# Rounded products in half of the second input projection, and two query tiles to an attention step

## The diff under test

In each panel the slices 4 to 7 are computed as three products of parts rounded to TensorE's short float32 form (high times high, high times rest, rest times high); slices 0 to 3 stay plain. ScalarE rounds the weights' high parts into a ring of four, GpSimd subtracts them for the rests. Both tiles now go through a slice together, so both are evacuated at the panel's end, and what TensorE does beside the first tile now comes after slice 3. ScalarE's order of evacuations, roundings and roots is new. VectorE does 20 of 28 half steps of the modulation before the gate product and 8 behind it. In the attention over rows, a step had one query tile and both branches (128 keys twice, then 256 twice); now it has one branch and both query tiles (128 and 256 keys).

```diff
@@ -1024,7 +1024,7 @@
                         if s >= SB:
                             pe.wait_ge(maxed, 2 * (s - SB) + 2)
                         for x in range(2):
-                            last = nc.tensor.matmul(s_bank[s % SB][:, x * S:x * S + w["nk"]], w["qT"][x], w["kT"][x],
+                            last = nc.tensor.matmul(s_bank[s % SB][:, x * S:x * S + w["nk"][x]], w["qT"][x], w["kT"][x],
                                                     start=True, stop=True)
                         last.then_inc(scored, 1)
                     if 0 <= s - TURN < N:
...
@@ -1035,10 +1035,9 @@
                             pe.wait_ge(exped, 2 * j + 2)
                         if j >= 2:
                             pe.wait_ge(pt_ready, j - 1)
-                        tiles = w["nk"] // P
                         for x in range(rows(w)):
-                            for k in range(tiles):
-                                c = (x * tiles + k) * P
+                            for k in range(w["nk"][x] // P):
+                                c = (x * w["nk"][0] // P + k) * P
                                 last = nc.tensor.transpose(banks[2 + j % 2][:, c:c + P], slot(j, x)[:, k * P:(k + 1) * P],
                                                            ident[:, :])
                         last.then_inc(turned, 1)
@@ -1047,10 +1046,11 @@
                         pe.wait_ge(pt_ready, j + 1)
                         if j >= 2:
                             pe.wait_ge(out_done, outs_by[j - 2])
-                        tiles = w["nk"] // P
                         for x in range(rows(w)):
+                            tiles = w["nk"][x] // P
                             for k in range(tiles):
-                                last = nc.tensor.matmul(banks[4 + j % 2][:, x * HD:(x + 1) * HD], pt_sb[j % 2][:, x * tiles + k, :],
+                                last = nc.tensor.matmul(banks[4 + j % 2][:, x * HD:(x + 1) * HD],
+                                                        pt_sb[j % 2][:, x * w["nk"][0] // P + k, :],
                                                         w["v"][x][k], start=(k == 0), stop=(k == tiles - 1))
                         last.then_inc(pv_done, 1)
 
...
@@ -2046,6 +2046,16 @@
     RAW2 = zone("cmp_raw_twice", [P, NT, 2, D_GROUPS, 2, HD])
     room = zone("square_room", [P, 1536])
     K_SLC, K_WIN, M_Q = 2304, 2560, 3352
+    PLAIN = KD // 2
+    SPLIT = KD - PLAIN
+    SRC_HIGH = nc.alloc_sbuf_tensor_at("odd_src_high", [P, SPLIT, S], F32R, offset=RINGS + PLAIN * S * 4)
+    mix_at = odd_mix_end - NT * MIX * 4
+    SRC_LOW = nc.alloc_sbuf_tensor_at("odd_src_low", [P, SPLIT, S], F32R, offset=mix_at)
+    HIGH_RING = [nc.alloc_sbuf_tensor_at(f"odd_w_high{i}", [P, 512], F32R, offset=mix_at + SPLIT * S * 4 + i * 2048)
+                 for i in range(3)]
+    HIGH_RING.append(zone("odd_w_high3", [P, 512], F32R))
+    LOW_SLOTS = [nc.alloc_sbuf_tensor_at(f"odd_w_low{i}", [P, SLOT // 4], F32R, offset=o)
+                 for i, o in enumerate((PANELS, PANELS + SLOT, WORK_END - SLOT))]
     dq = lambda h: DQT[:, 2 * (h % 4) + h // 4, :]
 
     def odd_input():
@@ -2068,7 +2078,30 @@
                 "k_copied", "m_turned", "k_cmp_turned", "conv_done", "conv_turned"))
         squared, mean_done, root_done, normed = (
             [sem(f"odd_{x}{b}") for b in range(2)] for x in ("squared", "means", "roots", "normed"))
-        turned_act, turned_dve, _, turn_ahead, turn_behind = turned_rows(odd_rows, [(HT, C("l1_norm", 0, 8), None)])
+        rows_turned, src_plain_act, src_plain_dve, src_high, src_low, w_high, w_low, used = (
+            sem(f"odd_{x}") for x in ("rows_turned", "src_plain_act", "src_plain_dve", "src_high", "src_low", "w_high", "w_low",
+                                      "w_used"))
+        norm_gain = lambda k: C("l1_norm", k)
+        turned_bank = lambda k: banks[4 + k % 4][:, 0:S]
+
+        def slice_of(i, k):
+            n = ODD_PANELS[i][1]
+            return slots[ps[i] % 3][:, k * n:(k + 1) * n]
+
+        def low_of(i, k):
+            n = ODD_PANELS[i][1]
+            return LOW_SLOTS[ps[i] % 3][:, k * n:(k + 1) * n]
+
+        def high_of(i, k):
+            return HIGH_RING[(i * SPLIT + k - PLAIN) % 4][:, 0:ODD_PANELS[i][1]]
+
+        def wait_high_used(eng, q):
+            i, k = divmod(q, SPLIT)
+            if k == SPLIT - 1:
+                eng.wait_ge(acc_ready, group(2 * i + 1) + 1)
+            else:
+                eng.wait_ge(used, i * (SPLIT - 1) + k + 1)
+
         flat = lambda a, w: P1[:, :, a:a + w]
         heads = lambda a, w: P1[:, :, a:a + w].rearrange("p t (g d) -> p t g d", d=HD)
         rows_of = [(1536, 512, dg[:, 0, :], 0, 0), (K_SLC, P, dg[:, 1, :], 1024, 16), (K_WIN, P, dg[:, 1, :], 1280, 20)]
@@ -2158,22 +2191,46 @@
                                                            ident[:, :])
                             last.then_inc(conv_turned, 1)
 
+                def turn(k):
+                    if k >= 4:
+                        pe.wait_ge(src_plain_act if k % 2 else src_plain_dve, (k - 4) // 2 + 1)
+                    for t in range(NT):
+                        last = nc.tensor.transpose(banks[4 + k % 4][:, t * P:(t + 1) * P], odd_rows[:, t, k * P:(k + 1) * P],
+                                                   ident[:, :])
+                    last.then_inc(rows_turned, 1)
+
+                for k in range(3):
+                    turn(k)
                 for i, p in enumerate(ps):
                     n = ODD_PANELS[i][1]
-                    w = slots[p % 3][:, 0:KD * n].rearrange("p (k n) -> p k n", k=KD)
                     wait_panel(pe, p)
-                    for t in range(NT):
-                        j = 2 * i + t
-                        wait_acc_free(pe, group(j))
-                        for k in range(KD):
-                            if j == 0:
-                                turn_ahead(pe, k)
-                            last = nc.tensor.matmul(acc_bank(group(j))[:, 0:n], HT[:, k, t * P:(t + 1) * P], w[:, k, :],
-                                                    start=(k == 0), stop=(k == KD - 1))
-                            if j == 0:
-                                turn_behind(pe, k)
-                        last.then_inc(acc_ready, 1)
-                        beside(j)
+                    wait_acc_free(pe, group(2 * i))
+                    wait_acc_free(pe, group(2 * i + 1))
+                    for k in range(KD):
+                        if k < PLAIN:
+                            if i == 0:
+                                pe.wait_ge(src_plain_act if k % 2 else src_plain_dve, k // 2 + 1)
+                            products = ((HT[:, k, :], slice_of(i, k)),)
+                        else:
+                            if i == 0:
+                                pe.wait_ge(src_low, k - PLAIN + 1)
+                            pe.wait_ge(w_low, i * SPLIT + k - PLAIN + 1)
+                            high, low = high_of(i, k), low_of(i, k)
+                            xh, xl = SRC_HIGH[:, k - PLAIN, :], SRC_LOW[:, k - PLAIN, :]
+                            products = ((xh, high), (xh, low), (xl, high))
+                        for t in range(NT):
+                            for x, (lhs, w) in enumerate(products):
+                                last = nc.tensor.matmul(acc_bank(group(2 * i + t))[:, 0:n], lhs[:, t * P:(t + 1) * P], w,
+                                                        start=(k == 0), stop=(k == KD - 1 and x == 2))
+                            if k == KD - 1:
+                                last.then_inc(acc_ready, 1)
+                        if PLAIN <= k < KD - 1:
+                            last.then_inc(used, 1)
+                        if i == 0 and k + 3 < KD:
+                            turn(k + 3)
+                        if k == PLAIN - 1:
+                            beside(2 * i)
+                    beside(2 * i + 1)
 
             @block.scalar
             def _(act):
@@ -2201,15 +2258,38 @@
                     act.wait_ge(mean_done[b], 1)
                     nc.scalar.activation(ss[:, 1, cols], ss[:, 0, cols], ACT.Sqrt).then_inc(root_done[b], 1)
 
-                turned_act(act)
-                evac(0, 1, 2, 3, 4)
+                def round_w(i, lo, hi):
+                    for x in range(lo, hi):
+                        q = i * SPLIT + x
+                        if x == 0:
+                            wait_panel(act, ps[i])
+                        if q >= 4:
+                            wait_high_used(act, q - 4)
+                        nc.scalar.activation(high_of(i, PLAIN + x), slice_of(i, PLAIN + x), ACT.Copy).then_inc(w_high, 1)
+
+                for k in range(KD):
+                    if k < PLAIN and k % 2 == 0:
+                        continue
+                    act.wait_ge(rows_turned, k + 1)
+                    if k < PLAIN:
```

(107 more changed lines are left out.)

## The computation

```python
def odd_layer(x, mem_n, pos, norm_g, w_in, c_conv_w, c_conv_b, c_norm, d_qnorm, d_knorm,
              cmp_pos_k, cmp_w1_k, cmp_w2_k, cmp_pos_v, cmp_w1_v, cmp_w2_v,
              m_wkv, m_qnorm, m_knorm, w_out):
    Bz, S, _ = x.shape                                  # 1, 256, 1024
    h = rms_norm(x, norm_g)
    c_a, c_b, c_g, d_q, d_kv, d_bg, d_g, m_q, m_g = split_cols(h @ w_in, ODD_SPLITS)
    y_c = conformer_conv(c_a, c_b, c_conv_w, c_conv_b, c_norm) * jax.nn.silu(c_g)
    kv = d_kv.reshape(Bz, S, 6, D_KV_GROUPS, HEAD_DIM)
    gates = jax.nn.sigmoid(d_bg.reshape(Bz, S, D_HEADS, 3))
    y_d = nsa(d_q.reshape(Bz, S, D_HEADS, HEAD_DIM), kv, gates, pos, d_qnorm, d_knorm,
              cmp_pos_k, cmp_w1_k, cmp_w2_k, cmp_pos_v, cmp_w1_v, cmp_w2_v) * jax.nn.silu(d_g)
    y_m = memory_attention(m_q, mem_n, m_wkv, m_qnorm, m_knorm) * jax.nn.silu(m_g)
    return x + jnp.concatenate([y_c, y_d, y_m], axis=-1) @ w_out

def conformer_conv(a, b, conv_w, conv_b, norm_g):
    h = a * jax.nn.sigmoid(b)
    hp = jnp.pad(h, ((0, 0), (C_KERNEL - 1, 0), (0, 0)))
    y = lax.conv_general_dilated(hp, conv_w[:, None, :], window_strides=(1,), padding='VALID',
                                 dimension_numbers=('NWC', 'WIO', 'NWC'),
                                 feature_group_count=C_WIDTH) + conv_b
    return jax.nn.silu(rms_norm(y, norm_g))
```

## Where the time went without the edit

| | |
|---|---|
| time, median of three | 2407.1 us (2406.67 to 2408.31) |
| profiled execution: its time, its span | 2406.08 us, 2404.8 us |
| TensorE busy | 2330.3 us, 97% |
| VectorE busy | 1856.5 us, 77% |
| ScalarE busy | 1149.7 us, 48% |
| GpSimd busy | 178.3 us, 7% |
| the projection's products in the trace (L2171) | 224.8 to 340.8 us |
| the attention of this layer | 347 to 388 us |
| TensorE busy, 240 to 330 us | 90.0 of 90 us |
| TensorE busy, 345 to 388 us | 40.34 of 43 us |
| one GpSimd subtraction-sized operation, 128x512 (L3610) | 1641 ns |

### One profiled run, no edit

One profiled execution on the slowest core, in us unless ns is written; L12 is line 12 of the kernel. 1 busy time (PEld: TensorE's weight loads), 2 busy tenths in 40 slices (PEclk: granted clock), 3 DMA queues, 4 the chain that ended last, 5 costly groups with the idle time before them and its releaser, 6 DMA issues. The chain is left out here.

```text
span 2404.8 us, 36868 instructions
## 1 busy us (share of the span) xinstructions
PE 2330.3 (97%) x11673; PEld 1907.1 (79%) x11673; DVE 1856.5 (77%) x4221; ACT 1149.7 (48%) x1992; POOL 178.3 (7%) x204
## 2 busy tenths in 40 slices
PE   7989999999999999999999999999999999999997
PEld 5766467868887888888888867788788888888886
DVE  5677776778997788888888855699877777777776
ACT  5674247332385544444444436317744444444443
POOL 1000000001470000000000000026400000000000
PEclk9999999999999999999999999999999999999999
DMA  7534740572214677776676741411255555555553
GB/s 258 192 108 149 241 162 36 193 271 80 88 37 167 247 258 248 252 257 251 250 260 253 253 172 71 149 49 58 89 193 191 192 192 192 190 189 188 188 190 135
DMA packets 144610, 429.28 MB, mean 179 GB/s; under 512 B 15230, under 2 KB 21374, under 8 KB 144510
## 3 DMA queue, kind: packets, MB, share of 16 engines
q1 hardware_dynamic: 144510, 428.08, 50.7%
HBM read 426.99 MB, written 1.05 MB: 178 GB/s over the span
## 5 line engine op out<-in xcount | busy, mean ns | idle before, releaser
L3500 PE MATMUL bank<-v_parts,weighted_high 128*128 128x512 f32 x1936 | 524.4, 392 | 0.5 <-DVE weighted_low L3646 0.5
L3486 PE MATMUL bank<-h_t_parts,u_t_high 128*128 128x512 f32 x1792 | 442.7, 389 | 0.2 <-DVE u_t_low L3621 0.2
L3500 PEld LDWEIGHTS bank<-v_parts,weighted_high 128*128 128x128 f32 x1936 | 348.1, 189 | 65.7 <-issue 2.6
L3486 PEld LDWEIGHTS bank<-h_t_parts,u_t_high 128*128 128x128 f32 x1792 | 336.3, 188 | 70.4 <-DVE u_t_low L3621 0.7
L3568 ACT ACTIVATE u_t_high<-u_ring 128x1024 fp32r<-128x1024 f32 x224 | 237.8, 1061 | 173.7 <-DMA u_ring<-in_peer_u 168.6
L3587 ACT ACTIVATE activated<-activated 128x256 f32<-128x256 f32 x224 | 93.9, 419 | 468.6 <-DVE activated L3634 468.6
L3621 DVE TENSOR_TENSOR u_t_low<-u_ring,u_t_high 128x1024 fp32r<-128x1024 f32 x224 | 273.8, 1222 | 36.0 <-ACT u_t_high L3568 28.5
L3500 PE MATMUL bank<-v_parts,weighted_low 128*128 128x512 f32 x968 | 299.0, 390 | 0.0
L3628 DVE TENSOR_TENSOR v_parts<-v_ring,v_parts 128x1024 fp32r<-128x1024 f32 x240 | 291.9, 1216 | 4.0 <-ACT v_parts L3575 4.0
L3575 ACT ACTIVATE v_parts<-v_ring 128x1024 fp32r<-128x1024 f32 x240 | 252.9, 1054 | 55.7 <-PE bank L3500 54.9
L3489 PEld LDWEIGHTS bank<-h_t_parts,u_t_low 128*128 128x128 f32 x1792 | 244.5, 190 | 17.4
(11 more groups left out here) (601 smaller groups left out, 3473.0 us busy)
## 6 DMA issues: line engine op xcount, KB each, us to landing
v_ring<-in_peer_v SPq DMA_DIRECT2D x242, 512.0 KB, 3.4
u_ring<-in_peer_u SPq DMA_DIRECT2D x224, 512.0 KB, 4.6
panel<-in_l_w_in SPq DMA_DIRECT2D x15, 2048.0 KB, 8.3
late_tiles<-in_ada_w SPq DMA_DIRECT2D x54, 512.0 KB, 4.3
mod_ring<-in_ada_w SPq DMA_DIRECT2D x42, 512.0 KB, 4.8
panel<-in_peer_w_q SPq DMA_DIRECT2D x8, 2048.0 KB, 7.8
early_u<-in_peer_u SPq DMA_DIRECT2D x22, 512.0 KB, 3.5
panel<-in_l_w_out SPq DMA_DIRECT2D x4, 2560.0 KB, 8.9
```

The costliest lines, as they stand in the source:

```text
L3486: nc.tensor.matmul(banks[2 + k][:, :], UTH[:, k, j, :], H2[:, j, :, :].rearrange("p a s -> p (a s)"), start=(j == 0), stop=False, skip_gro ...
L3500: last = nc.tensor.matmul(banks[4 + 2 * t + half][:, :], w[:, t * P:(t + 1) * P], v[k][:, half * 512:(half + 1) * 512], start=opens and n ...
```

## A guess before measuring

TensorE, busy almost throughout, and VectorE's convolution were taken to bound the second input projection. Sum: 2407.1 + 4 (projection stage ending later) - 2 (attention) = about 2409 us, range 2402 to 2417.

## Timing with the edit

The edit cost 0.58% of the run time.

| | before | after |
|---|---|---|
| time, median | 2407.57 us (2406.67 to 2408.31) | 2420.84 us (2418.24 to 2423.04) |
| span of the profiled execution | 2404.8 us | 2417.0 us |
| TensorE busy | 2330.3 us | 2324.8 us |
| VectorE busy | 1856.5 us | 1882.6 us |
| GpSimd busy | 178.3 us | 228.0 us |

The ratio after to before is 1.0058, with a 95% interval of 1.0046 to 1.0069: 13.3 us slower, outside the range that was given. (The median before is of four executions here, of three in the first table.) TensorE did have less work. VectorE did 26 us more, though the change adds to it only four operations of 0.48 us and takes two of that length away.

A forecast was written before the change was run, and what follows sets the result against it.

The forecast's parts named there:

- TensorE's gain: Second input projection: rounded products save 0.38 us per slice, about 10.6 us; only about 2 us can reach the end.
- The late fourth panel: Projection: load issued behind the last modulation tiles, about 261 instead of 256.4; panel near 271, TensorE idles 6 us.
- The step that failed: End of VectorE's convolution: root at 312.5 plus 32.9 us unbroken work gives 345.4 against 339.0; stage about 4 us later.
- ScalarE's first square root: Projection's end: root behind both evacuations of the sixth panel, at about 312.5 instead of just before 306.07.
- fit beside a 12.3 us panel: Projection: GpSimd's four subtractions, 1.64 us each, fit within the time of one panel.
- a term of its own that was mis-sized: Projection: panels four to six end near 309 instead of 310.
- The sentence on the slower side: Clearly slower, about 2418, if GpSimd's subtraction takes twice its time beside the convolution (13 us per panel) or TensorE's clock falls.
- Waits that the forecast had right in kind: VectorE's chain held back by later modulation tiles, fourth panel near 271 and root at about 312.5; stage about 4 us later.
- The clock: TensorE's clock may fall after the idle stretch before the fourth panel; then about 2418 us.
- The attention: Attention steps: same work in equal portions instead of light and heavy ones, 2 us given back.

## Review

### Why the prediction was wrong

The measured time was 2420.8 us, against a forecast of 2409 with a range up to 2417.

**The main cause** of the slower time is that GpSimd's 32 subtractions, put beside VectorE's work to relieve it, slow that work, and VectorE's convolution is the chain that sets the end of the projection. In VectorE's timeline a modulation tile takes 2.17 us beside GpSimd and 1.22 alone, and the first 52 operations of the convolution 30.11 us instead of 22.17. Such subtractions added to the kernel before, on a spare tile that nothing waits for, made it 7.8 us slower by themselves (2414.16 against 2406.34 us). Cutting them to eight columns in the changed kernel, which leaves out the rests of the weights but no product, brought 2420.8 down to 2415.8 us. Putting back an earlier order in two places as well (all modulation tiles ahead of the gate product, ScalarE's square root ahead of the sixth panel's evacuations) brought it to 2409.4.

The Trainium skill, "SBUF — State Buffer", section "Who interferes with whom", has this as a rule: a VectorE instruction with two inputs in SBUF contends with a GpSimd instruction that reads SBUF, because they share a read interface, and that interface is an exclusive lock. The trace agrees that the two slow each other: where GpSimd subtracts almost without a pause, six of eight VectorE operations of 1.22 us take 2.17 to 2.20 (the others 1.65 and 2.07), and GpSimd's subtraction, 1.27 us with VectorE idle, takes 2.1 (8.39 us for four). Both run at one pace, 2.1 to 2.2 us for a pair, a little less than the 2.5 us of the two one after the other. The traces show the slowing on both sides, not the interface.

**TensorE's gain was priced rightly and was worthless.** The forecast had 0.38 us less per slice, 12.3 us for a panel instead of 13.9; the trace has 12.3 (239.09 to 251.44). It also had the gain limited by VectorE's chain, which ended only 2 us ahead of TensorE's last turning. That was so: TensorE finished its last panel at 341.7 us and then waited 10.3 us for VectorE.

**The late fourth panel** was foreseen, but not how late: issued at about 261 and there near 271, with an idle stretch of 6 us. It was issued at 264.4 and TensorE started on it at 273.4, after 8.5 us. Slowed modulation tiles are not the reason: with the subtractions cut to eight columns and the tiles at their old 1.22 us, the load was issued at 263.0, and TensorE waited 8.9 us and started at 274.1. With the load issued earlier and full subtractions that wait vanished and the time stayed at 2421.5 us; but the convolution then started 5.5 us later, so this does not price the load alone. In which way the queue of loads makes the panel late is not shown.

**The step that failed** was the end of VectorE's chain: the forecast had ScalarE's first square root (the root, for the norms of queries and keys) at 312.5 and 32.9 us of unbroken work behind it, so 345.4; it ended at 353.3. VectorE's work was taken at its times of before, with GpSimd judged only by whether it keeps up with TensorE ("fit beside a 12.3 us panel"). It did keep up: TensorE waited for it once, 0.7 us. What was put at nothing is what it takes from VectorE: 13.6 us on the convolution and 3.8 on the additions of positions beside it. Of the 7.9 us by which the end was missed, 4.0 lie behind the root, where four subtractions made the 32.9 us into 36.9. The other 3.9 lie ahead of it, where two delays ended almost together: slowed VectorE came to the root at 315.7, and the root was there at 316.4. The second of these is a term of its own that was mis-sized: the sixth panel ended at 313.1 instead of 309, as the fourth came 2.4 us later than forecast and its first half lost 1.8 us to a lower clock. With the subtractions cut to eight columns the root still came at 317.1, and the chain ended at 350.1.

The sentence on the slower side asked whether GpSimd would run at twice its time, and so looked at the wrong one of the two engines: beside the convolution a subtraction took 1.43 us, less than the 1.64 forecast. That its price, 2418, lies near the measured time is luck.

**Waits that the forecast had right in kind** were hidden by this. With the slowing removed, VectorE waited 10.2, 2.4 and 3.6 us, 16.2 in all, for what the late panels and the root bring, and the kernel was still 9.4 us slower than before (2415.75 against 2406.34 us). With the two places of the order put back too, the kernel was 2.4 us slower than before. So the order was a real second cause, worth about 6 us where the first is gone and nothing measurable where it is there (2422.5 us with the order put back and full subtractions).

**The clock.** The forecast feared a lower clock after the idle stretch ahead of the fourth panel, as part of the slower side. It came: the first half of that panel took 8.80 us instead of 7.03, with 0.50 granted from 273 to 276 us. A second stretch was not foreseen. After its wait for VectorE TensorE ran at a granted clock of 0.50 from 345 to 360 us, its 1.2 GHz level, where it had 1.00 before, and the first 32 products of the attention took 6.55 us instead of 3.81, 2.7 more. It goes with the wait: with subtractions added to the kernel before, TensorE waited 4.2 us there and these products took 5.83, and with the new attention steps alone it did not wait and they took 3.81. Some is given back behind the attention, where TensorE had been at the low clock before the change (0.50 from 395 to 400 us): from its first turning there to the first products of rounded parts it took 8.7 us before and 7.4 after. The new attention steps alone gave 7.4 too, so this gain may be theirs.

**The attention** was given 2 us back. The new steps alone measured 1.2 us (ratio 0.9995, interval 0.9985 to 1.0005), which cannot be told from none.

Still open: the convolution had other stretches beside GpSimd than in the kernel with added subtractions, so the share of each VectorE operation was not measured one by one; what an earlier load of the fourth panel gives once the slowing is gone; and what the projection gives with the subtractions on another engine wasn't tried.

### What to carry to other kernels

GpSimd is not a free helper where VectorE is busy with operations of two operands: price an operation moved to GpSimd by what it takes from VectorE (here 17 us of stretching in a chain of 77 us, from twenty subtractions that took GpSimd 26 us, about 1 us for each of 512 columns), and first ask which engine's chain sets the end, since here only about 2 of TensorE's 10 us were ever to be had. When a change brings two delays that run side by side, removing either one shows less than it costs; remove both, and each alone, before saying what either costs.

### What the runs showed that I had not expected

Where GpSimd subtracted almost without a pause, most VectorE operations of 128x1024 took 2.17 to 2.20 us instead of 1.22, and GpSimd's 128x512 went from 1.27 us to about 2.1. GpSimd's filling of a tile with zeros, an operation without an input, slowed neither: its 128x2048 took 1.81 us as before, and the VectorE operations beside it 1.21 to 1.23. Thirty-two subtractions, 1.35 us each in the mean, that nobody waits for cost a whole kernel 7.8 us. With subtractions of eight columns, 0.20 and 0.24 us at the median in two kernels, the convolution's groups had their times of before to 0.01 us, and the eight additions took 0.1 us more.
